# Gelu products moved to GpSimd between gather issues, and windowed keys turned by TensorE

### What does this kernel compute?

```python
# compress_blocks: an MLP over overlapping blocks of the cached keys (c=0) and values (c=1)
h = sum(proj[m][:, m:m + nc] for m in range(r)) + (pe_bias + b1)[None, None, :, None, :]
out = jnp.einsum('bncgh,chd->bncgd', jax.nn.gelu(h), w2)   # second layer
# nsa_core: three branches for every query
s_c = jnp.einsum('bqgrd,bngd->bqgrn', qg, kc)                  # compressed blocks
p_c = masked_softmax(s_c, ...)
imp = jnp.einsum('bqgn,nj->bqgj', p_c.sum(axis=3), overlap)    # picks the top 16 of 65 blocks
s_s = jnp.einsum('bqgrd,bgqnkd->bqgrnk', qg, ks)               # selected blocks
s_w = jnp.einsum('bqgrd,bwgd->bqgrw', qg, kw)                  # window of the last 512 tokens
o = g[..., 0:1] * o_c + g[..., 1:2] * o_s + g[..., 2:3] * o_w
```

### What does the change do?

Both products of both gelu halves are now done by GpSimd (before, VectorE did those of the keys' half), and their places between gather issues and pair sums are new. ScalarE therefore adds the two constants in both halves. The windowed keys are no longer turned in 32x32 blocks by VectorE; TensorE transposes them into bank 2, ScalarE copies them out, and four matmuls with 128-row weights replace 64 with 32-row weights. They run after the eighth `inner`, and the signal `sc_s` moves there. Some semaphores are shared.

```diff
+        KWT = PTS[:, 0:4 * P]
...
@@ GpSimd
+            def gelu_cubic(b, c):
+                pool.wait_ge(sem("cmp_sq"), 2 * b + c + 1)
+                nc.gpsimd.tensor_tensor(hgx, hgx, HXS[:, :, :], ALU.mult).then_inc(sem("cmp_poly"), 1)
+            def gelu_product(b, c):
+                pool.wait_ge(sem("cmp_tanh"), 2 * b + c + 1)
+                nc.gpsimd.tensor_tensor(hgx, hgx, HXS[:, :, :], ALU.mult).then_inc(sem("cmp_g"), 1)
...
-            for k in range(5, NX):
-                pair_sums_of(0, k)
+            pair_sums_of(0, 5)
+            gelu_cubic(0, 0)
+            pair_sums_of(0, 6)
+            gelu_product(0, 0)
+            pair_sums_of(0, 7)
             for b in range(1, DB):
                 pool.wait_ge(sem("v_copy"), 4 * b)
                 pool.wait_ge(sem("sc_s"), b)
                 slc_load(b)
                 for k in range(XR):
                     pair_sums_of(b, k)
+                gelu_cubic(b - 1, 1)
                 if b + 1 < DB:
                     pool.wait_ge(sem("cmp_mm"), NX * b)
-                    cmp_load(b + 1, range(4))
-                pool.wait_ge(sem("cmp_sq"), 2 * b)
-                nc.gpsimd.tensor_tensor(hgx, hgx, HXS[:, :, :], ALU.mult).then_inc(sem("cmp_poly"), 1)
+                    cmp_load(b + 1, range(2))
+                gelu_product(b - 1, 1)
                 if b + 1 < DB:
-                    cmp_load(b + 1, range(4, 8))
-                pool.wait_ge(sem("cmp_tanh"), 2 * b)
-                nc.gpsimd.tensor_tensor(hgx, hgx, HXS[:, :, :], ALU.mult).then_inc(sem("cmp_g"), 1)
-                for k in range(XR, NX):
-                    pair_sums_of(b, k)
+                    cmp_load(b + 1, range(2, 6))
+                pair_sums_of(b, 4)
+                pair_sums_of(b, 5)
+                gelu_cubic(b, 0)
+                if b + 1 < DB:
+                    cmp_load(b + 1, range(6, 7))
+                gelu_product(b, 0)
+                if b + 1 < DB:
+                    cmp_load(b + 1, range(7, 8))
+                pair_sums_of(b, 6)
+                pair_sums_of(b, 7)
+            gelu_cubic(DB - 1, 1)
+            gelu_product(DB - 1, 1)
...
@@ TensorE
-                pe.wait_ge(sem("kt_t"), b * 5 + 5)
+                pe.wait_ge(sem("kt_t"), b * QG + QG)
...
-                for k in range(4):
-                    for i in range(4):
-                        for a_ in range(QG):
-                            matmul(PS[group(a_), sc_banks[i], 8 * 32:KW], qb[group(i), k, :], WBV[group(i), a_, 0, 32 * k:32 * k + 32],
-                                   k == 0, k == 3)
-                matmul(PS[:, 7, KW:KW + 2 * DS], q4, knew[:, :, :].rearrange("p a q -> p (a q)"), True, True).then_inc(sem("sc_s"), 1)
+            def window_turned(b):
+                pe.wait_ge(sem("win_in"), 48 * b + 48)
+                for a_ in range(QG):
+                    last = nc.tensor.transpose(PS[:, 2, a_ * P:(a_ + 1) * P], WBV[:, a_, 0, :], ident[:, :])
+                last.then_inc(sem("win_t"), 1)
+            def window_scores(b):
+                pe.wait_ge(sem("win_ev"), b + 1)
+                for a_ in range(QG):
+                    matmul(PS[group(a_), 7, 8 * 32:8 * 32 + WQ], q4[:, group(a_)], KWT[:, a_ * P:(a_ + 1) * P], True, True)
+                matmul(PS[:, 7, 8 * 32 + WQ:8 * 32 + WQ + 2 * DS], q4, knew[:, :, :].rearrange("p a q -> p (a q)"), True, True).then_inc(sem("sc_s"), 1)
...
                         cmp_scores(b)
+                        window_turned(b)
                         block_scores(b)
                     outer(b, 4 * c + 3)
                     inner(b, 4 * c + 3)
+                    if c:
+                        window_scores(b)
...
@@ ScalarE
-                if c == 0:
-                    nc.scalar.activation(hgx, HXS[:, :, :], ACT.Square).then_inc(sem("cmp_sq"), 1)
-                else:
-                    link(nc.scalar.activation(hgx, HXS[:, :, :], ACT.Square, scale=GELU_C ** 0.5))
-                    nc.scalar.activation(hgx, hgx, ACT.Identity, bias=1.0).then_inc(sem("cmp_sq"), 1)
+                link(nc.scalar.activation(hgx, HXS[:, :, :], ACT.Square, scale=GELU_C ** 0.5))
+                nc.scalar.activation(hgx, hgx, ACT.Identity, bias=1.0).then_inc(sem("cmp_sq"), 1)
...
                 cmp_exponential(b)
+                act.wait_ge(sem("win_t"), b + 1)
+                nc.scalar.activation(KWT, PS[:, 2, :], ACT.Copy).then_inc(sem("win_ev"), 1)
                 values_kept(b, (2, 3))
...
@@ VectorE
-                else:
-                    dve.wait_ge(sem("win_in"), 48 * b + 48)
-                    keys = WBV[:, :, 0, :]
...
-                gelu_poly(b)
                 keys_in(b, 0)
-                gelu_last(b)
...
                 keys_in(b, 3)
-                keys_in(b, 4)
                 cmp_softmax(b)
```

More of the change, by code:

```diff
@@ L450, in _ @@
                 for k in range(4):
-                    sp.dma_start(zR[i * 32:(i + 1) * 32, k, :, :], zS[k * 32:(k + 1) * 32, 0:R, :]).then_inc(sem("q_blocks"), 16)
+                    sp.dma_start(zR[i * 32:(i + 1) * 32, k, :, :], zS[k * 32:(k + 1) * 32, 0:R, :]).then_inc(sem("s0_in"), 16)
             for b in range(DB):
@@ L681, in _ @@
                     cmp_load(0, (t,))
-            pool.wait_ge(sem("s0_in"), 16 * 33)
+            pool.wait_ge(sem("s0_in"), 16 * 49)
             weight_sum(0)
@@ L1248, in importance @@
                        ).then_inc(sem("imp"), 1)
-            pe.wait_ge(sem("s0_in"), 16 * 33)
+            pe.wait_ge(sem("s0_in"), 16 * 49)
             for b in range(DB):
@@ L1661, in squared @@
                     act.wait_ge(sem("cmp_v"), b)
-                if c == 0:
-                    nc.scalar.activation(hgx, HXS[:, :, :], ACT.Square).then_inc(sem("cmp_sq"), 1)
-                else:
-                    link(nc.scalar.activation(hgx, HXS[:, :, :], ACT.Square, scale=GELU_C ** 0.5))
-                    nc.scalar.activation(hgx, hgx, ACT.Identity, bias=1.0).then_inc(sem("cmp_sq"), 1)
+                link(nc.scalar.activation(hgx, HXS[:, :, :], ACT.Square, scale=GELU_C ** 0.5))
+                nc.scalar.activation(hgx, hgx, ACT.Identity, bias=1.0).then_inc(sem("cmp_sq"), 1)
             def tanh(b, c):
                 act.wait_ge(sem("cmp_poly"), b * 2 + c + 1)
-                if c == 0:
-                    nc.scalar.activation(hgx, hgx, ACT.Tanh, scale=GELU_A * GELU_C).then_inc(sem("cmp_tanh"), 1)
-                else:
-                    link(nc.scalar.activation(hgx, hgx, ACT.Tanh, scale=GELU_A))
-                    nc.scalar.activation(hgx, hgx, ACT.Identity, bias=1.0).then_inc(sem("cmp_tanh"), 1)
+                link(nc.scalar.activation(hgx, hgx, ACT.Tanh, scale=GELU_A))
+                nc.scalar.activation(hgx, hgx, ACT.Identity, bias=1.0).then_inc(sem("cmp_tanh"), 1)
             def value_rows(b):
@@ L1718, in _ @@
             act.wait_ge(sem("zs"), 8)
-            act.wait_ge(sem("q_blocks"), 16 * 16)
+            act.wait_ge(sem("s0_in"), 16 * 49)
             for b in range(DB):
@@ L2204, in keys_in @@
             def keys_in(b, a_):
[L2206 to L2210, removed]
-                    dve.wait_ge(sem("win_in"), 48 * b + 48)
-                    keys = WBV[:, :, 0, :]
+                if a_ == 0:
+                    dve.wait_ge(sem("slc_in"), 16 * b + 16)
+                keys = slc_rows[:, 8 * a_:8 * a_ + 8, 0, :]
                 nc.vector.transpose(keys, keys).then_inc(sem("kt_t"), 1)
@@ L2223, in hidden_in @@
                 nc.vector.tensor_tensor(hx[:, :, :, 0], hx[:, :, :, 0], even, ALU.subtract).then_inc(sem("cmp_hx"), 1)
[L2225 to L2233, removed]
             def cmp_softmax(b):
@@ L2264, in masked @@
                 dve.wait_ge(sem("sc_s"), b + 1)
[L2265 to L2269, removed]
+                new = slice(8 * 32, 8 * 32 + WQ + 2 * DS)
+                nc.vector.tensor_tensor(PSC[:, 0:WQ + 2 * DS], PS[:, 7, new], wpen[:, :], ALU.add).then_inc(sem("sc_ev"), 1)
                 slc = PSC[:, C_SLC:C_SLC + SQW].rearrange("p (t i j e) -> p i t j e", t=8, i=4, e=2)
@@ L2276, in maxima @@
             def maxima(b):
-                dve.wait_ge(sem("sc_ev"), 7 * b + 7)
+                dve.wait_ge(sem("sc_ev"), 5 * b + 5)
                 link(nc.vector.tensor_reduce(smx[:, 0, 0:1], PSC[:, C_WIN:C_WIN + WQ + DS], AX.X, ALU.max))
@@ L2306, in _ @@
             for n in range(1, QG):
-                nc.vector.tensor_copy(grow[n * ROWS:(n + 1) * ROWS, :, :], grow[0:ROWS, :, :]).then_inc(sem("grow4"), 1)
-            dve.wait_ge(sem("grow4"), QG - 1)
+                nc.vector.tensor_copy(grow[n * ROWS:(n + 1) * ROWS, :, :], grow[0:ROWS, :, :]).then_inc(sem("zs"), 1)
+            dve.wait_ge(sem("zs"), 8 + QG - 1)
             for b in range(DB):
```

### Where does the old version spend its time?

One profiled execution on the slowest core, in us unless ns is written; L12 is line 12 of the kernel. 1 busy time (PEld: TensorE's weight loads), 2 busy tenths in 40 slices (PEclk: granted clock), 3 DMA queues, 4 the chain that ended last, 5 costly groups with the idle time before them and its releaser, 6 DMA issues.

```text
span 1266.3 us, 21528 instructions
## 1 busy us (share of the span) xinstructions
PE 1159.3 (92%) x8726; PEld 912.6 (72%) x8726; DVE 723.0 (57%) x1544; ACT 318.7 (25%) x759; POOL 284.7 (22%) x333
## 2 busy tenths in 40 slices
PE   6999999788997898888889899899999999999996
PEld 3677776656766676676667678688887888878884
DVE  2653341897776667676776544555546454472335
ACT  2111110635662333333333321322111111100004
POOL 7200000247448434633562100200002000000000
PEclk8699999877999888898989999899999999999997
DMA  7733441347006635643663122512121221312202
GB/s 277 265 135 145 169 152 39 104 154 193 16 2 235 257 135 224 267 176 139 265 271 139 61 103 80 187 67 100 67 100 66 75 90 59 119 40 90 92 1 71
DMA packets 36850, 165.47 MB, mean 131 GB/s; under 512 B 4968, under 2 KB 15816, under 8 KB 27608
## 3 DMA queue, kind: packets, MB, share of 16 engines
q1 hardware_dynamic: 25304, 94.78, 20.6%
q0 software_dynamic: 11312, 69.38, 14.1%
q10 hardware_dynamic: 144, 0.04, 0.0%
HBM read 158.84 MB, written 9.24 MB: 133 GB/s over the span
## 4 chain that ended last, share of the span: by engine, by line
PE 73%; DVE 8%; POOL 7%; issue 5%; DMA 4%; ACT 2%; SPq 0%; POOLq 0%; ACTq 0%; DVEq 0%
PE PS L366 72%; POOL zreg L671 2%; DMA VX<-out_dram 2%; POOL sreg L650 1%; DMA ringreg<-in_slc_dram,idx 1%; POOL creg L650 1%; PE PS L1169 1%; DMA ptc<-in_ptab_dram 1%; POOL ptc L519 1%; POOL zreg L710 1%; ACT trunk L1809 1%; DVE w L2408 1%; DVE sreg L2456 1%; POOL zreg L706 1%; DVE sreg L2070 0%
## 5 line engine op out<-in xcount | busy, mean ns | idle before, releaser
L366 PE MATMUL PS<-mixreg,w 128*128 128x272 f32 (+1 forms) x596 | 139.8, 386 | 9.9 <-DVE mixreg L2065 4.2
L366 PE MATMUL PS<-creg,ringreg 128*128 128x272 f32 (+1 forms) x564 | 144.4, 400 | 2.5 <-ACT creg L1498 1.8
L366 PE MATMUL PS<-mixreg,ringreg 128*128 128x272 f32 (+1 forms) x532 | 132.4, 402 | 2.6 <-DMA ringreg<-in_w_o_dram 1.6
L366 PEld LDWEIGHTS PS<-mixreg,w 128*128 128x128 f32 x596 | 109.9, 194 | 32.4 <-issue 8.3
L366 PEld LDWEIGHTS PS<-creg,ringreg 128*128 128x128 f32 (+1 forms) x564 | 104.4, 187 | 32.5 <-issue 9.0
L366 PEld LDWEIGHTS PS<-mixreg,ringreg 128*128 128x128 f32 (+1 forms) x532 | 100.1, 191 | 25.5 <-DMA ringreg<-in_w_o_dram 2.0
L366 PE MATMUL PS<-zreg 128*32 128x128 f32 (+4 forms) x832 | 109.8, 330 | 8.7 <-POOL zreg L671 4.8
L366 PE MATMUL PS<-creg,w 128*128 128x256 f32 (+1 forms) x432 | 114.3, 413 | 0.0
L366 PEld LDWEIGHTS PS<-creg,w 128*128 128x128 f32 x432 | 86.5, 204 | 17.6 <-issue 3.1
L366 PEld LDWEIGHTS PS<-zreg 128*32 128x32 f32 (+2 forms) x832 | 74.8, 145 | 23.7 <-issue 5.7
L366 PE MATMUL PS<-mixreg,sreg 128*128 128x272 f32 x352 | 87.2, 395 | 0.0
(11 more groups left out here) (398 smaller groups left out, 1884.7 us busy)
## 6 DMA issues: line engine op xcount, KB each, us to landing
ringreg<-in_w_ada_dram SPq DMA_DIRECT2D x24, 1024.0 KB, 6.5
ringreg<-in_w_f_dram SPq DMA_DIRECT2D x22, 1024.0 KB, 4.8
ringreg<-in_w_in_dram SPq DMA_DIRECT2D x11, 1024.0 KB, 4.9
ringreg<-in_w_f_dram SPq DMA_DIRECT2D x8, 704.0 KB, 4.4
creg<-in_w_f_dram SPq DMA_DIRECT2D x8, 704.0 KB, 6.9
sreg<-in_win_dram SPq DMA_DIRECT2D x8, 512.0 KB
ringreg<-in_w_o_dram SPq DMA_DIRECT2D x4, 1024.0 KB, 9.0
out_dram<-in_win_dram SPq DMA_DIRECT2D x1, 4064.0 KB
```

What stands on the lines that cost most here:

```text
L366: return nc.tensor.matmul(o, lhsT, rhs, start=start, stop=stop, **kw)
```

### How fast was the old version?

| | before |
|---|---|
| median of 3 runs | 1261.2 us (1259.56 to 1264.24) |
| the profiled execution's own time | 1268.03 us |
| span of its profile | 1266.3 us |
| mean granted TensorE clock | 0.937 |
| PE (TensorE) busy | 1159.3 us, 92% |
| DVE (VectorE) busy | 723.0 us, 57% |
| ACT (ScalarE) busy | 318.7 us, 25% |
| POOL (GpSimd) busy | 284.7 us, 22% |

### Did it help?

Faster: a run takes 1.2% less time than it did.

| | before | after |
|---|---|---|
| median | 1260.38 us (4 runs, 1259.01 to 1264.24) | 1246.0 us (4 runs, 1244.03 to 1248.09) |
| ratio to the kernel before | | 0.9881, 95% interval 0.9852 to 0.991 |
| the profiled execution's own time | 1268.03 us | 1244.03 us |
| span of its profile | 1266.3 us | 1242.3 us |
| mean granted TensorE clock | 0.937 | 0.945 |

The kernel became 14.4 us faster; 44 us was forecast. The two profiled executions differ by 24.0 us, since the one of the kernel before was 7.7 us slower than its median and that of the kernel after 2.0 us faster.

A forecast was written before the change was run, and what follows sets the result against it. TensorE was taken as the path almost everywhere, held once a round by GpSimd. 7 to 8 us a round, less 1 to 2, gave 7 times 6.2 (43 us), plus 2 us in the first round: 1216 us, range 1200 to 1238.

The forecast's parts named there:

- GpSimd's second product comes 6 us earlier, and TensorE's idle for it goes: In each round, the product ends about 6 us earlier against the scores; 4 us of TensorE's 5.19 us idle go.
- Two us of slow clock go with it: The eight TensorE passes after that idle, 3.73 us at the lower clock, would take 1.97 us; 2 us a round.
- The windowed keys save 2 us of TensorE's work a round: Four transposes (0.7 us) and four wide products (about as much at most) replace 3.3 us of TensorE a round.
- 0.6 us was foreseen: The scores signal moves behind one outer and inner group, some 0.6 us later for GpSimd.
- The importance comes 2 us earlier, which VectorE's chain wants, and VectorE loses 3 us of work a round: In each round, hidden sums and importance come 2 us earlier for VectorE's chain, and VectorE has 3 us less work.
- One to two us a round off for late even halves and closely packed gathers: Deduction of 1 to 2 us a round: even gelu half queues on GpSimd, reaching TensorE just in time; gathers packed closer.
- The strongest way to the other side: Late even half and last gather hold VectorE's turns; 7 us a round of waits, about 1268 us; slower given 0.03.
- The sum of 1216 us: Forecast time of the whole kernel: 43 us gained over seven rounds with a wait, and 2 us in the first.
- the first round, which was to give 2 us: The first of eight rounds of the sampled batches, counted apart from the seven with a wait: 2 us gained.

### Why was the prediction wrong?

The main cause: a 65-column addition on VectorE, which forms the block scores from two SBUF tiles, stands still for as long as GpSimd runs its four pair sums and the gelu cubic back to back. The change lengthened that run and brought VectorE to its start. The addition took 0.94 us on average before and 5.21 us after, where its own length is 0.23 us. With nothing but its second operand, and the input of the penalty behind it (a compare-and-multiply of 65 columns), moved to PSUM, the changed kernel went from 1246.0 to 1215.06 us. Those 31 us are the missing gain: 44 us were forecast, 14.4 us came, and 45 to 47 us came without the hold (by the kernel before as timed with the first result, 1260.38 us, or beside that run, 1262.05 us). The same edit in the kernel before gained about 3 us (ratio 0.9974, 95% interval 0.9949 to 0.9998), so the 31 us are not what the edit is worth anywhere.

- **GpSimd's second product comes 6 us earlier, and TensorE's idle for it goes.** Right: from the gather to that product it took 17.0 us before and 9.5 us after, 7.4 us less, and TensorE's idle of 5.19 us became 0.46 us instead of the 1 us foreseen.
- **Two us of slow clock go with it.** Not in the kernel as changed. TensorE idled in a new place, 3.24 us for VectorE's turn of the fifth part, and the eight passes behind that took 3.35 us where they take 1.97 us at the upper level. The granted clock (the first number behind the five engines' busy times) was 0.57 from 557 to 560 us:

```profile
557.00:560.00 3.00, 3.00 (x9) 2.36 (x10) 2.96 (x6) 1.07 (x6) 2.73 (x3) 0.57 1.00 386
```

  With the hold gone the same passes took 1.95 us and the granted clock was 1.00 from 420 to 668 us, so this gain was there to be had.
- **The windowed keys save 2 us of TensorE's work a round.** Right as work: 3.3 us of small matmuls and issue gaps became 0.66 us of transposes and 0.43 us of products. Its worth depended on everything else. Alone it made the kernel 13 us slower (1275.13 us), since the signal for the next gather moved behind 3 us of other matmuls while GpSimd's list still set the round: TensorE's idle for GpSimd's product grew from 5.19 to 7.86 us, and from the matmuls behind that idle to the next gather it took 26.2 us instead of 25.3 us, 0.9 us more where 0.6 us was foreseen. On top of the gelu part it cost 12.8 us (1233.2 to 1246.0 us). On top of the gelu part with both operations reading PSUM it gained 10.8 us (1225.9 to 1215.06 us).
- **The importance comes 2 us earlier, which VectorE's chain wants, and VectorE loses 3 us of work a round.** This is the step that failed: it counted the earlier start as help for VectorE's chain and put what GpSimd's pair sums and cubic do to VectorE beside them at nothing. The importance came earlier against the pair sums, and that was the harm. In the kernel before VectorE reached the addition 3.7 us after they began, when 1.3 us of them were left, or after their end (four of the eight rounds, where it took its own 0.23 us). In the changed kernel it came 0.33 us after they began, and took 5.92 us in seven rounds of eight. Both kernels with the windowed keys' part and with SBUF operands, alone and in the whole change, begin the addition 1.31 us after the gather in the rounds shown; the two without that part begin it 4.7 us after. GpSimd's cubic, now set right behind the sums, made the run 1.3 us longer. The work that VectorE lost came back as waiting inside one instruction: that waiting grew from 5.7 to 39.9 us, and its busy time went from 723.0 to 726.4 us instead of falling.
- **One to two us a round off for late even halves and closely packed gathers.** Not seen: with the hold removed the six full rounds took 35.8 us each, 7.6 us less than before, where 6.2 us were counted after this deduction. The largest group of waits left to TensorE from 420 to 690 us was 8.0 us in six places, ahead of the windowed keys' transposes, for a transfer.
- **The strongest way to the other side: the even half late behind GpSimd's gathers, and the last gather landing so late that VectorE's turns wait, about 1268 us.** Its own terms give less, as seven rounds of 7 us on top of 1216 us are 1265 us. VectorE's turns did come late and TensorE waited for them (24.4 us in seven places from 420 to 690 us), but the holder was another: not the last gather landing late, but GpSimd's arithmetic.

The sum of 1216 us thus comes near the kernel that has no such hold (1215.06 us). That it does so to 1 us is luck in part: the six full rounds gave 7.6 us each in the traces and the last 5.4 us, where seven of 6.2 us were counted, and the first round, which was to give 2 us, became 0.9 us longer. A table in the trace before already showed the missing term: the addition had a mean of 942 ns against a shortest instance of 227 ns, and in the round without gathers it took 2.58 us, ending as the cubic ended (690.14 + 2.58 = 692.72, and 691.38 + 1.26 = 692.64):

```profile
690.14 2.58 DVE L2254 TENSOR_TENSOR score<-impA 128x65 f32<-128x65 f32 x1
...
691.38 1.26 POOL L706 TENSOR_TENSOR zreg<-zreg,hxs 128x512 f32<-128x512 f32 x1
```

The Trainium skill, on the page "SBUF — State Buffer", section "Who interferes with whom", states the rule: "A DVE instruction with two SBUF inputs contends with a GpSimd instruction that reads SBUF". The traces agree: 5.92 us with two SBUF inputs, 0.22 us with one of them in PSUM, beside the same pair sums. The Trainium skill, on the same page, section "SBUF: two separate sides", also states that whichever of the two starts first gets the shared pair of ports for the whole instruction, and the other blocks. Here the wait went on through five instructions of GpSimd, longer than one instruction, and the measurement decides. The runs themselves show the wait and what ends it; that the ports are the reason rests on the page.

The penalty has one tensor as input. It took 4.06 us beside GpSimd's run when it read SBUF, and 0.23 us when it read PSUM. The Trainium skill's page "VectorE: DVE Perf Modes", section "Why PSUM operands drop a tier", fits that: the mode in which one tensor is read through both SBUF ports cannot be used with a PSUM operand. No run here shows by itself which mode the penalty ran in.

What stays open: the windowed keys' part alone costs 13 us by the medians, but its profiled execution is only 5.1 us longer than that of the kernel before, and six rounds 6.9 us, so the traces do not show where the rest lies. Nor do they show why the last round of the changed kernel became 2.1 us longer (67.1 to 69.2 us); with the hold removed it took 61.7 us.

### What carries over to other kernels?

Before an operation is moved to GpSimd, or placed behind others there, look at which VectorE instructions with two SBUF inputs run beside it, and at those with one input as well, since some of them were held here (the penalty, a small copy) and some were not (the maxima, the replacements): a mean several times the shortest instance of the same shape can be a wait that the profile books as busy time. An earlier start of such an instruction gains nothing if it then starts inside GpSimd's run; here one operand each of two operations, put into an idle PSUM bank, was worth 31 us in the changed kernel, against 14.4 us for the whole change, and about 3 us in the kernel before, where the hold was short. And judge the halves of a change separately: one of these was worth 29 us alone, the other lost 13 us alone and gained 11 us once nothing was held.

### What did the runs show of the hardware?

- VectorE did not get in between GpSimd instructions that follow each other closely: in seven rounds the addition waited through five of them (four pair sums in 4.93 us and the cubic in 1.26 us, each with a semaphore wait of its own in the program), and in the round shown it ended 0.09 us after the last.
- The wait counts as busy time of the waiting instruction: 39.9 us of VectorE's 726.4 us of busy time in the changed kernel are such waiting, in one instruction of eight instances.
- A gather issue by GpSimd did not hold the penalty: it ran in 0.20 us while a gather was being issued (548.32 to 549.26 us in the trace of the gelu part alone, the penalty at 548.37 us).
- Freeing one operation let the wait appear in another: 5.92 us on the addition, then 4.06 us on the penalty. With both freed, a copy of three columns later in the round took 3.32 us instead of 0.17 us beside the next run of GpSimd; among the groups of waits that the profile lists for TensorE in that kernel from 420 to 690 us none is for VectorE.
- Maxima and replacements over 65 columns and copies of one column, all from SBUF to SBUF, were not held beside the pair sums: 0.21, 0.20 and 0.14 us, as in other places of the program.
